# Transposes of a pair's probabilities at the front of the gate product instead of in its middle

**Profiler page.** How to read it: one execution, slowest core, us unless ns; L and a number is a source line. 1 busy time by engine, 2 the same in 40 slices (tenths; PEclk the granted TensorE clock), 3 DMA queues, 4 the chain that set the end, 5 groups by cost and what they waited for, 6 DMA issues and landing times.

```text
span 1065.0 us, 13654 instructions
## 1 busy us (share of the span) xinstructions
PE 949.0 (89%) x5231; PEld 735.3 (69%) x5231; DVE 458.1 (43%) x919; ACT 258.8 (24%) x452; POOL 327.9 (31%) x192
## 2 busy tenths in 40 slices
PE   1699999999999999999999982899999999999960
PEld 1474877787777777787775541778887788877840
DVE  4725935576565846404554473221112211132217
ACT  0234244613552354325450210000000000000011
POOL 0240535384546644563632113300000000000066
PEclk9895999899999999899999995899999999999985
DMA  9930445335552565155544628399988999889543
GB/s 351 279 112 1 129 159 194 133 107 174 187 181 60 167 199 185 47 165 174 179 158 164 237 77 322 101 345 331 349 312 309 333 337 343 332 295 338 195 141 115
DMA packets 131883, 221.46 MB, mean 208 GB/s; under 512 B 8608, under 2 KB 70388, under 8 KB 131592
## 3 DMA queue, kind: packets, MB, share of 16 engines
q1 hardware_dynamic: 124792, 195.83, 53.7%
q10 hardware_dynamic: 4752, 16.78, 3.9%
q0 software_dynamic: 2304, 8.39, 2.2%
HBM read 206.01 MB, written 23.15 MB: 215 GB/s over the span
## 4 chain that ended last, share of the span: by engine, by line
PE 78%; DVE 6%; issue 5%; DMA 3%; ACT 3%; POOL 3%; SPq 0%; POOLq 0%; DVEq 0%; ACTq 0%
PE bank L768 11%; PE tr_both L768 11%; PE bank L779 11%; PE bank L534 9%; PE bank L536 8%; PE bank L535 8%; PE bank L671 5%; PE bank L554 2%; DMA arena<-in_w_ada 2%; PE bank L645 2%; PE bank L646 2%; PE bank L647 2%; PE bank L755 1%; PE bank L619 1%; PE tr_both L606 1%
## 5 line engine op out<-in xcount | busy, mean ns | idle before, releaser
L1347 POOL TENSOR_TENSOR wlo<-arena,whi 128x1024 fp32r<-128x1024 f32 x68 | 168.6, 2483 | 236.8 <-ACT whi L816 236.8
L534 PE MATMUL bank<-h_hi,whi 128*128 128x512 f32 x480 | 195.1, 406 | 7.6 <-DVE h_lo L978 3.3
L536 PE MATMUL bank<-h_hi,wlo 128*128 128x512 f32 x480 | 188.6, 393 | 0.0
L535 PE MATMUL bank<-h_lo,whi 128*128 128x512 f32 x480 | 188.2, 392 | 0.0
L768 PEld LDWEIGHTS bank<-mask_t,arena 128*128 128x128 f32 x1024 | 117.5, 195 | 4.3 <-issue 4.3
L768 PEld LDWEIGHTS tr_both<-mask_t,arena 128*128 128x128 f32 x1024 | 115.6, 192 | 3.8 <-issue 3.8
L768 PE MATMUL bank<-mask_t,arena 128*128 128x128 f32 x1024 | 117.7, 278 | 0.6 <-DVE mask_t L1273 0.6
L768 PE MATMUL tr_both<-mask_t,arena 128*128 128x128 f32 x1024 | 115.6, 275 | 0.0
L779 PE MATMUL bank<-arena,mask_t 128*128 128x512 f32 x256 | 114.1, 598 | 1.6 <-DVE mask_t L1280 0.9
L534 PEld LDWEIGHTS bank<-h_hi,whi 128*128 128x128 f32 x480 | 90.8, 189 | 34.0 <-issue 9.8
L1435 POOL DMA_INDIRECT mixedT<-y_slots,slot_i x4 | 3.9, 970 | 338.1 <-DMA y_slots<-soft 337.1
(11 more groups left out here) (175 smaller groups left out, 1148.4 us busy)
## 6 DMA issues: line engine op xcount, KB each, us to landing
arena<-in_w_exp_gate SPq DMA_DIRECT2D x16, 2048.0 KB, 9.1
arena<-in_w_exp_up SPq DMA_DIRECT2D x16, 2048.0 KB, 15.7
arena<-in_w_exp_down SPq DMA_DIRECT2D x16, 2048.0 KB, 14.6
arena<-in_w_ada SPq DMA_DIRECT2D x32, 512.0 KB, 3.7
arena<-in_w_merge_gate SPq DMA_DIRECT2D x32, 512.0 KB, 3.9
arena<-in_w_in SPq DMA_DIRECT2D x28, 512.0 KB, 3.9
arena<-row_bias SPq DMA_DIRECT2D x16, 640.0 KB, 5.1
arena<-in_w_ada SPq DMA_DIRECT2D x8, 1024.0 KB, 12.9
```

The source lines that it names most:

```text
L534: pe.matmul(ps[:], whi[:, slot, k, :], h_hi[:, k, :], start=(k == 0), stop=False)
L535: pe.matmul(ps[:], whi[:, slot, k, :], h_lo[:, k, :], start=False, stop=False)
L536: mm = pe.matmul(ps[:], wlo[:, slot, k, :], h_hi[:, k, :], start=False, stop=(k == KC - 1))
L1347: pool.tensor_tensor(wlo[:, slot], raw[:, slot], whi[:, slot].bitcast(F32), ALU.subtract).then_inc(lo_r, 1)
```

**Starting point.**

| What | Value |
|---|---|
| measured, median of 3 | 1066.55 us |
| the profiled execution's own time / its span | 1066.84 / 1065.0 us |
| TensorE (PE) busy | 949.0 us, 89% of the span |
| VectorE (DVE) busy | 458.1 us, 43% |
| ScalarE (ACT) busy | 258.8 us, 24% |
| GpSimd (POOL) busy | 327.9 us, 31% |
| mean granted TensorE clock | 0.938 of full speed |
| chain that ended last, by engine | PE 78%, DVE 6%, issue 5%, DMA 3%, ACT 3%, POOL 3% |

**Computes.**

```python
h = x * (1.0 + sc1) + sh1
proj = h @ w_in[l]
...
for m, o in enumerate((o_a, o_b, o_c, o_d)):       # o: softmax(q k^T + bias) v, per head
    gate = jax.nn.sigmoid(h @ w_merge_gate[l, m])
    term = gate * (o.reshape(B, S, MIX_WIDTH) @ w_branch[l, m])
    mixed = term if mixed is None else mixed + term
y = mixed @ w_out[l]
```

**Change tried.** In each step the transposes of pair q - 1 are issued straight after the scores of pair q, ahead of both halves of the gate product. No other engine's program changes, and the transposes of the last pair stay where they are, behind the loop.

```diff
                 for q in range(PSTEPS):
                     scores(q)
-                    gate_half(q, False)
                     if q >= 1:
                         turn(q - 1)
+                    gate_half(q, False)
                     gate_half(q, True)
                     if q >= 2:
                         values(q - 2)
```

**Effect.** About level: a run takes 0.45% less time than it did.

The changed kernel took 1062.38 us (median of 5 runs, 1060.89 to 1063.86) against 1067.60 us for the kernel before, run beside it (5 runs, 1066.28 to 1068.08): a ratio of 0.9955, 95% interval 0.994 to 0.997. On a second occasion, with more runs of both, it was 1063.94 us (12 runs, 1060.87 to 1067.51) against 1067.08 us (23 runs): 0.9972, interval 0.9961 to 0.9983. The profiled execution took 1061.19 us, near the fast end of these.

A forecast was written before the change was run, and what follows sets the result against it. The prediction took TensorE to bound the mixers. Its three terms, the last-turn wait 2.6 us, low-weight waits about 2 and restarts 2.5, made 7 us together, taken as 5 after losses: 1061.5 us, range 1057.5 to 1066.5.

The forecast's parts named there:

- TensorE is the bound in the mixers, and only waits and restarts can change: In the four mixers TensorE hardly stops between 200 and 560 us; instructions stay the same, so only waits and restarts give time.
- The wait for the low weights ahead of gate product 4: Gate product 4 starts by waiting 0.59 us; such waits total 2.1 us, and the earlier transposes fill them: about 2 us.
- one such restart in each of 28 steps: The gate product is no longer cut in two, saving one 0.09 us restart per step, an estimated 2.5 us.
- The wait of a mixer's last transposes for their probabilities: In front of the last turn: earlier transposes let exp run sooner, so this wait, 2.6 us over four mixers, goes.
- The new deadline: Earlier transposes need probabilities sooner: half a microsecond of slack in step 4, exp some 2 us earlier; about none in step 5.
- a danger on the other side: Softmax chain no faster in most steps, turns wait about 0.3 us, low activity lowers the clock: 1070 us; chance of slower 0.14.

**Why the time came out as predicted, and which steps of the reasoning failed.**

**The cause.** The kernel became faster because TensorE gets through the eight steps of a mixer sooner: 66.56 us instead of 67.15 in three mixers and 67.04 instead of 67.34 in the last, 2.06 us together, the same to 0.04 us in a second profile. It no longer waits for the low weights (2.7 us) and restarts once less in each of 28 steps (some 2.6 us, what remains of the sum), but it waits 2.7 us for VectorE's copy of the transposes before, which is new, and 0.5 us more, over the four mixers, for the last probabilities. On top of it the clock of TensorE was low for less of the time in the branch products that follow: 50.72 instead of 55.14 us for all four in the profiles. Over all runs, the kernel before averaged 1067.3 us (39 runs, standard deviation 1.4) and the changed one 1063.5 us (17 runs, 1.8), a gain of 3.8 us with a standard error of 0.5.

So 2.1 us are the steps. The other 1.7 us, give or take 0.5, go with the clock. In the executions with a recorded clock its mean was 0.9366 of full speed before (34 executions) and 0.9387 after (17), a difference of 0.0021 with a standard error of 0.0005. Where both kernels were granted 0.938, the one before took 1065.9 us (7 executions) and the changed one 1063.5 (5), 2.4 us less; a straight line through all 51, time against clock, puts them 2.3 us apart at the same clock, with a standard error of 0.3. These means are of the whole execution. So the changed kernel did run at a higher clock, and what is left at the same clock agrees with the 2.1 us of the steps. Why the reordered steps come with a higher clock is not shown.

**What the clock part rests on.** Behind its steps each mixer has a branch product of 48 matmuls, and TensorE waits 1.59 us ahead of it. With six matmuls that nobody reads put into that wait, nothing else touched, the kernel before took 1061.2 instead of 1066.8 us and its first three branch products ran at full clock in 11.0 us each, where they had taken 13.9, 12.6 and 13.8 us with a granted clock of 0.50 to 0.54 at their start. The changed kernel with the same filling took 1060.2 us. Unfilled the two were 5.2 us apart at first and 3.1 us in the larger comparison; filled they were 1.0 us apart, with runs that overlap. The filling does not always hold the clock: in the profile of the filled changed kernel it fell twice among the small matmuls ahead of it. How long it is low also differs between executions of one kernel: each of the kernel before had a mean granted clock between 0.934 and 0.939. The Trainium skill, "TensorE: Matmul & The Clock Gate", Part 1, says that the window of activity behind the clock is free-running and does not reset when a kernel starts; this spread agrees. A try to bring the low clock back by giving each mixer its old length (2.4 us of matmuls added) cost 1.5 us where 4 to 5 were expected, and the mean clock did not fall (0.939), so the length of a mixer is not the handle.

Point by point:

- *TensorE is the bound in the mixers, and only waits and restarts can change.* Right for the steps. But its longest waits, 1.59 us ahead of each branch product, were not among those the prediction read, and there the clock could fall.
- *The wait for the low weights ahead of gate product 4 is filled by the transposes, about 2 us.* Right, and a little more: four waits, 2.7 us in all four mixers, are gone.
- *TensorE loses 0.09 us at each change of kind of matmul, and one such restart in each of 28 steps goes, 2.5 us.* Right in kind and size. Steps 1, 2, 3 and 6, which have no such wait before or after, became 0.07 to 0.12 us shorter (step 2 from 7.40 to 7.28 us).
- *The wait of a mixer's last transposes for their probabilities, 2.6 us over four mixers, goes because exp runs earlier.* This step failed. The wait grew to 3.1 us. Exp did run earlier (it started at 312.35 before and at 308.09 after, of which 3.2 us are the earlier start of that step's scores), but it was not what ended last. VectorE's reciprocal stands behind an accumulation of 128 x 1024 elements that takes 1.27 us alone and took 3.50 us beside GpSimd's subtraction of weights. It comes 7.12 us after the first scores of its step in the kernel before and in the changed one alike, while TensorE reaches the transposes sooner. With the reciprocal put first in that step alone, the wait vanished and the four mixers became 3.3 us shorter.
- *The new deadline: transposes placed earlier need their inputs earlier; slack of half a microsecond in step 4, with exp some 2 us earlier, and about nothing in step 5, where the bias comes late.* Right for both. In step 4 of the second mixer the probabilities were ready at 279.02 us and the scores ended at 281.59, 2.6 us of slack. But the loss of step 5 was named as a risk and given no place in the sum: there the transposes wait until VectorE has copied out those before them. It cost 0.59 us in three mixers and 0.94 us in the last, 2.7 us, as much as the filled waits gave. With the transposes of step 5 alone left in the middle, the mixers became 2.6 us shorter.
- *The sum, 7 us less some loss, taken as 5.* The time of 1062.38 us lies in the range and near the 1061.5 predicted, but by luck: two errors met. Per mixer, in us: restarts -0.7 (what remains of the measured steps when the waits are taken off), filled wait -0.6, new wait +0.6, last transposes +0.1, about -0.6; four mixers make 2 us, not 5. The rest came from the clock, which the prediction had only as a danger on the other side, with a slower kernel of 1070 us.

**What to carry to other kernels.**

When work of a bound engine is moved earlier, price the new deadline for every step and not for a typical one, and put it into the sum: here one step in eight gave back what another had won. Before a wait is put down to the engine that the profile names, look at what stands ahead of the releasing instruction in its own engine's order: a two-element reciprocal behind a long accumulation held everything. For changes of a few microseconds, compare the stretches that the change touches (steps of 67.15 and 66.56 us repeat to 0.04 us) and the granted clock elsewhere, and many runs: two single profiles said 5.6 us, the average 3.8, executions at the same granted clock 2.3.

**What the runs showed of the hardware.**

- A wait of 1.59 us behind a stretch of small matmuls (16 of one column, then 16 of 128) can cost more than itself. Where the clock fell to 1.2 GHz there, the branch product took 12.6 to 13.9 us instead of 11.0. Six useless matmuls in that wait made the kernel before 5.6 us faster. In one filled profile the clock fell among the small matmuls themselves, with that wait filled.
- VectorE's accumulation of 128 x 1024 took 1.27 us alone and 3.50 us when it started at 307.96 beside two of GpSimd's subtractions, which ended at 310.39; it ended 1.07 us after them. The scaling of two elements beside it took 1.25 us instead of 0.17. The Trainium skill, "SBUF — State Buffer", under "SBUF: two separate sides", calls the port pair that VectorE and GpSimd share a lock held for a whole instruction, on which the other one blocks; for VectorE it names, among others, instructions with two inputs in SBUF, as this accumulation is. These rows agree, and with the accumulation at 308.90, behind the subtractions, it took 1.28 us. The 128 x 512 additions of VectorE that read PSUM took 0.69 us beside the same subtractions as without them.
